# Mixer slots of a decoder layer: separate banks for P's two halves and for mix_in's transposes, second scores ahead of W_o's second half, copies between the pairs of scores and exps

**Profile.** One profiled execution on the slowest core, in us unless ns is written; L12 is line 12 of the kernel. 1 busy time (PEld: TensorE's weight loads), 2 busy tenths in 40 slices (PEclk: granted clock), 3 DMA queues, 4 the chain that ended last, 5 costly groups with the idle time before them and its releaser, 6 DMA issues.

```text
span 1619.6 us, 27981 instructions; the slowest of 8 cores (1600.4 to 1619.6 us)
## 1 busy us (share of the span) xinstructions
PE 1442.7 (89%) x8634; PEld 714.8 (44%) x8634; DVE 1013.6 (63%) x1880; ACT 789.0 (49%) x1795; POOL 511.8 (32%) x553
## 2 busy tenths in 40 slices
PE   1777989889889765999999999999999999999997
PEld 0444545444444432444444444444444444444453
DVE  4467675677787643765755755755755746756762
ACT  1456666667667542543543543533534534534521
POOL 1234233253353332332332332322322322322321
PEclk9989998899899777999999999999999999999999
DMA  9489353566843456942022022022031031022003
GB/s 271 164 184 194 74 105 71 107 136 118 164 94 57 76 83 126 176 94 52 1 53 52 1 57 49 1 65 40 1 72 33 1 79 27 0 56 36 9 15 53
DMA packets 38061, 123.40 MB, mean 76 GB/s; under 512 B 4795, under 2 KB 14233, under 8 KB 37578
## 3 DMA queue, kind: packets, MB, share of 16 engines
q0 software_dynamic: 21584, 53.84, 21.4%
q1 hardware_dynamic: 14720, 66.13, 15.3%
q10 hardware_dynamic: 1612, 1.63, 0.4%
HBM read 104.99 MB, written 54.24 MB: 98 GB/s over the span
## 4 chain that ended last, share of the span: by engine, by line
PE 45%; DVE 16%; issue 14%; ACT 12%; POOL 6%; DMA 4%; DVEq 1%; POOLq 1%; SPq 0%; ACTq 0%
PE ps L1566 19%; PE ps L1550 11%; DVE cc L1731 6%; ACT cc L1651 6%; POOL a_sb L1846 5%; PE ps L611 4%; PE ps L512 3%; DVE mx L986 3%; ACT cc L1658 2%; PE ps L561 2%; DMA y_prompt<-z 2%; DVE z L1055 1%; ACT z L834 1%; ACT xb L765 1%; DMA W_up<-w_in 1%
## 5 line engine op out<-in xcount | busy, mean ns | idle before, releaser
L1731 DVE SCALAR_TENSOR_TENSOR cc<-ps,cwb,cc 128x510 f32<-128x510 f32 x704 | 480.8, 744 | 198.2 <-ACT cc L1651 180.3
L1550 PE MATMUL ps<-xT,W_up 128*128 128x512 bf16 x2176 | 482.8, 380 | 31.8 <-DVE cc L1731 31.1
L1651 ACT ACTIVATE cc<-ps,cwb 128x510 f32<-128x510 f32 x352 | 257.3, 774 | 362.9 <-POOL a_sb L1846 245.6
L1846 POOL TENSOR_TENSOR a_sb<-cc,cc 128x510 bf16<-128x510 f32 x176 | 225.4, 1281 | 453.7 <-ACT cc L1658 427.5
L1550 PEld LDWEIGHTS ps<-xT,W_up 128*128 128x128 bf16 x2176 | 206.3, 98 | 302.8 <-issue 68.7
L1566 PE MATMUL ps<-W_dn,a_sb 128*128 128x512 bf16 (+1 forms) x1408 | 308.6, 379 | 0.0
L1566 PEld LDWEIGHTS ps<-W_dn,a_sb 128*128 128x128 bf16 (+1 forms) x1408 | 149.7, 107 | 146.5 <-issue 1.5
L1252 POOL TENSOR_TENSOR stat<-stat,mhalf 128x1 f32<-128x1 f32 (+1 forms) x103 | 69.0, 670 | 332.2 <-DVE stat L410 331.6
L795 ACT ACTIVATE P<-ps,nm 128x256 bf16<-128x256 f32 (+2 forms) x264 | 119.6, 463 | 97.4 <-DVE nm L988 67.3
L512 PE MATMUL ps<-xT,W_in 128*128 128x512 bf16 x576 | 149.4, 408 | 0.0
L1550 PE MATMUL ps<-xT,W_in 128*128 128x512 bf16 x640 | 141.8, 379 | 0.2 <-DVE cc L1731 0.2
(11 more groups left out here) (207 smaller groups left out, 1492.7 us busy)
## 6 DMA issues: line engine op xcount, KB each, us to landing
y_prompt<-z POOLq DMA_DIRECT2D x56, 512.0 KB, 5.3
x<-xp SPq DMA_DIRECT2D x32, 512.0 KB, 6.7
x_in<-y_prompt SPq DMA_DIRECT2D x28, 512.0 KB, 4.0
W_up<-w_up POOLq DMA_DIRECT2D x16, 384.0 KB, 6.0
W_dn<-w_down POOLq DMA_DIRECT2D x2, 2816.0 KB, 65.9
W_up<-w_in SPq DMA_DIRECT2D x8, 640.0 KB, 12.7
W_up<-w_o SPq DMA_DIRECT2D x8, 512.0 KB, 6.0
y_prompt<-z POOLq DMA_DIRECT2D x8, 504.0 KB, 5.6
```

The costliest lines, as they stand in the source:

```text
L1550: ins = pe.matmul(out=bank(t, bk), lhsT=up_weights(t, hv, j, c), rhs=t.x1nT[:, c, :], start=(c == 0), stop=(c == 7))
L1651: act.activation(out=t.cc[k % 2][hv][:, 0:WOUT], in_=bank(t, GV[k % 2][hv])[:, 2:512], func=AF.Identity, bias=t.cwb[:, ch, 3:4], scale=t.c ...
L1731: dve.scalar_tensor_tensor(out=c, in0=bank(t, GV[k % 2][hv])[:, i:i + WOUT], scalar=t.cwb[:, hv * NJ + j, i:i + 1], in1=c, op0=ALU.mult, o ...
L1846: pool.tensor_tensor(out=t.a_sb[:, j, 0:WOUT], in0=c[0][:, 0:WOUT], in1=c[1][:, 0:WOUT], op=ALU.mult).then_inc(s.a_mul, 1)
```

**Starting point.**

| | before |
|---|---|
| median of 3 runs, us | 1620.39 (1617.71 to 1820.71) |
| profiled execution, us | 1620.89, span 1619.6 on the slowest core |
| cores, us | 1600.4 to 1619.6 |
| busy over the span | PE 89%, VectorE 63%, ScalarE 49%, GpSimd 32% |
| 400 to 500 us (mixer): busy us of 100, PEclk | PE 87.19, VectorE 76.04, ScalarE 69.98, GpSimd 43.16, PEclk 0.93 |
| 800 to 900 us (FFN): busy us of 100, PEclk | PE 97.75, VectorE 58.97, ScalarE 42.84, GpSimd 28.37, PEclk 1.00 |
| GpSimd L1252, a power of one or two columns | 103 times, mean 670 ns |
| P's transposes, L561 | first at 85.5, last at 590.4 us |

**Computes.**

```python
# mixer of one decoder layer; D_MODEL 1024, 8 heads x 64, 2 kv heads, window 128, 33 blocks of 128 rows
h = rms_norm(x, g_pre_mix)
q, k, v, u = mixer_projection(h, w_in, b_in)
# attention over the band of 256 keys of a block
s = jnp.einsum('...qkgd,...skd->...kgqs', q, k) * SM_SCALE - slopes * dist      # masked to the window
m = jnp.maximum(jnp.max(s, axis=-1, keepdims=True), sink)
p = jnp.exp(s - m)
w = p / (jnp.sum(p, axis=-1, keepdims=True) + jnp.exp(sink - m))
attn = jnp.einsum('...kgqs,...skd->...qkgd', w, v)
# trailing means over 2/4/8/16 positions minus the token, times w_pool of the group
pool = multiscale_pool(u, 0, w_pool, pool_scale)
mix = jnp.concatenate([rms_norm(attn, g_attn_out), rms_norm(pool, g_pool_out)], axis=-1) @ w_o
x = x + rms_norm(mix, g_post_mix)
# then the conv FFN, which the change does not touch
...
```

**Modification.** P's two halves are transposed into two banks, 5 and 0, each with a semaphore for its copy; mix_in's transposes go to bank 6, behind the pooling product. TensorE does the second scores of block p+1 ahead of W_o's second half. ScalarE and VectorE copy P's halves (VectorE also mixT) between the first and the second pair of scores and exps. ScalarE does the second exps ahead of the square of the pooling product, and the square of W_o's second half behind that. VectorE does the second scores ahead of g_mean, and some of the differences ahead of attn.

```diff
+PTBS = (PTB, TRB)
...
     def pt(p, half):
         pe.wait_ge(s.probs, 8 * p + 4 * half + 4)
-        wait_bank(claim(PTB, s.pt_sb, 2 * p + half + 1))
+        wait_bank(claim(PTBS[half], s.pt0_sb if half == 0 else s.pt1_sb, p + 1))
         for n in range(8):
-            ins = pe.transpose(out=bank_bf(t, PTB)[:, n, :], in_=t.P[half][:, n // 2, (n % 2) * 128:(n % 2 + 1) * 128],
+            ins = pe.transpose(out=bank_bf(t, PTBS[half])[:, n, :], in_=t.P[half][:, n // 2, (n % 2) * 128:(n % 2 + 1) * 128],
                                identity=t.ident_b[:])
...
     # pv
-        pe.wait_ge(s.pt_sb, 2 * p + 2)
+        pe.wait_ge(s.pt0_sb, p + 1)
+        pe.wait_ge(s.pt1_sb, p + 1)
...
     def e_tr(p):
-        wait_bank(claim(TRB, s.mixT, p + 1))
+        wait_bank(claim(PVB, s.mixT, p + 1))
...
     # TensorE, slot p
         pv(p)
         sample(p)
+        if p + 1 < NSLOT:
+            qk(p + 1, 1)
         if p > 0:
             wo(p - 1, 1)
-        if p + 1 < NSLOT:
-            qk(p + 1, 1)
         pool_mm(p)
...
     # ScalarE, slot p
         if p + 1 < NSLOT:
-            exps(p + 1, 0, (0, 1))
+            exps(p + 1, 0, (0,))
         pt_evac(p)
+        if p + 1 < NSLOT:
+            exps(p + 1, 0, (1,))
         part(0)
...
         f_sq_attn(p)
+        if p + 1 < NSLOT:
+            exps(p + 1, 1, (0, 1))
+        f_sq_pool(p)
         if p > 0:
             g_sq(p - 1, 1)
-        f_sq_pool(p)
         if p + 1 < NSLOT:
-            exps(p + 1, 1, (0, 1))
             sink_exp(p + 1)
...
     # VectorE, slot p
         if p + 1 < NSLOT:
             score(p + 1, 0, 0)
-            score(p + 1, 0, 1)
         pt_evac(p)
         if p > 0:
             mixT(p - 1)
+        if p + 1 < NSLOT:
+            score(p + 1, 0, 1)
...
-        attn(p)
-        sample(p)
         if sn is not None and bi == 2:
             diff(sn, 0)
         if sn is not None and bi == 3:
             diff(sn, 1)
-            diff(sn, 2)
-        if p > 0:
-            g_mean(p - 1)
+        attn(p)
+        sample(p)
         if p + 1 < NSLOT:
             score(p + 1, 1, 0)
             score(p + 1, 1, 1)
             sink_diff(p + 1)
+        if sn is not None and bi == 3:
+            diff(sn, 2)
+        if p > 0:
+            g_mean(p - 1)
         f_mean(p)
         if p > 0:
             z_out(p - 1)
```

More of the change, by code:

```diff
@@ L160, in build_program @@
         s.qk = sem("qk")
-        s.pt_sb = sem("pt_sb")
+        s.pt0_sb = sem("pt0_sb")
+        s.pt1_sb = sem("pt1_sb")
         s.pt_tr = sem("pt_tr")
@@ L597, in e_tr @@
         pe.wait_ge(s.mix_p, p + 1)
-        wait_bank(claim(TRB, s.mixT, p + 1))
+        wait_bank(claim(PVB, s.mixT, p + 1))
         for c in range(8):
-            ins = pe.transpose(out=bank_bf(t, TRB)[:, c, :], in_=t.mix_in[p % 2][:, c * 128:(c + 1) * 128], identity=t.ident_b[:])
+            ins = pe.transpose(out=bank_bf(t, PVB)[:, c, :], in_=t.mix_in[p % 2][:, c * 128:(c + 1) * 128], identity=t.ident_b[:])
         ins.then_inc(s.g_tr, 1)
@@ L805, in pt_evac @@
             act.wait_ge(s.pv, p)
-        act.copy(out=t.PT[1][:], in_=bank_bf(t, PTB)).then_inc(s.pt_sb, 1)
+        act.copy(out=t.PT[1][:], in_=bank_bf(t, TRB)).then_inc(s.pt1_sb, 1)
     def f_sq_attn(p):
@@ L1006, in pt_evac @@
             dve.wait_ge(s.pv, p)
-        dve.tensor_copy(out=t.PT[0][:], in_=bank_bf(t, PTB)).then_inc(s.pt_sb, 1)
+        dve.tensor_copy(out=t.PT[0][:], in_=bank_bf(t, PTB)).then_inc(s.pt0_sb, 1)
     def attn(p):
@@ L1043, in mixT @@
             dve.wait_ge(s.wo_mm, 2 * p)
-        dve.tensor_copy(out=t.mixT[:], in_=bank_bf(t, TRB)).then_inc(s.mixT, 1)
+        dve.tensor_copy(out=t.mixT[:], in_=bank_bf(t, PVB)).then_inc(s.mixT, 1)
     def g_mean(p):
```

**Estimate beforehand.** The prediction took TensorE to nearly bound the 33 mixer slots, idling in short waits. It set +25 us for mix_in against -20 us for PT and -4 us in the last slots, near zero: 1622 us, range 1592 to 1646.

**After the run.** The edit cost 2.2% of the run time.

The changed kernel took 1657.72 us in the median against 1621.39 us of the kernel before in the same runs. The ratio is 1.0219, 95% interval 1.0172 to 1.0266: about 36 us slower. The profiled execution took 1659.91 us, with a span of 1658.7 us on the slowest core. One execution of the changed kernel took 1834.75 us, with four cores at a granted clock of 0.81 to 0.82, and one of the kernel before 1820.71 us; the ratio leaves such executions out.

The account below looks back on a forecast made before the run.

Parts of the forecast that it names:

- The waits that the change aims at would go: TensorE's waits in the mixer slots, 21.3 us for xT, 17.5 for PT, 22.1 before the next scores, would vanish.
- some 50: Gain in us over 33 slots from the three aimed-at waits, if nothing stood behind them.
- g_mean, the mean of z's squares, comes late and turns them into a wait for mix_in: In a slot, g_mean starts 5.3 to 5.6 us after P·V, so TensorE waits longer for mix_in before its transposes.
- A cost of 0.9 us a slot, 25 us in all: Longer wait before mix_in's transposes: about +0.9 us in 28 slots, +25 us.
- The forecast's own terms: Delay from P·V to mix_in's transposes: about 5.6 + 0.4 + 0.7 + 1.41 + 0.48, given as 8.7 us instead of 7.8.
- The waits for PT give back 20 us: TensorE's waits for PT before P's second half would go, about -20 us.
- The last slots, without projections, give back 4 us: The last slots without projections would gain about 0.8 us each, -4 us.
- Near zero: Sum of the mixer slots' gains and losses, giving 1622 us; within 2% had chance 0.70.
- +25 and -24: Mixer slots: +25 us for the longer mix_in wait, against -20 us of PT waits and -4 us in the last slots.
- The way named as the strongest to slower: Late mix_in holds all 33 slots at 1 us, clock drops, PT waits give nothing: 1655 us; slower by over 2%, 0.16.

Follow-up runs that it names:

- the kernels with the squares early: Changed kernel with ScalarE's and VectorE's tail of the slot put back, 1628.83 us; changed kernel with only ScalarE's squares put ahead of the second exps, 1593.60 us.

**Why the prediction was wrong.**

**The main cause.** In the changed kernel ScalarE makes the four second exps ahead of the squares of the pooling product and of W_o's second half. VectorE needs both squares for its means before it can go on, and everything that it still has to do in the slot (scaling z and mix_in, the copies of xT, PT and mixT, the next maxima) queues behind the means. With ScalarE's order alone put back, and all the rest of the change kept, the kernel took 1593.60 us instead of 1657.72. The time between the first and the last of mix_in's transposes fell from 533.2 to 466.6 us, so the late squares cost 64 us. About three quarters of that are TensorE's waits: in the means of six cores these fell from 111 to 59 us in the mixer. The rest is TensorE's busy time, 415 against 398 us, at a granted clock of 0.90 against 0.95. The gain that the rest of the change brings, 28 us against the kernel before, was buried under the late squares.

**The waits that the change aims at would go.** Right. TensorE had waited 21.3 us for xT, 17.5 us for PT and 22.1 us for P between 150 and 650 us; after, the first two are gone and the third is 4.5 us. They add to 60.9 us; the forecast's "some 50" was low, and it enters no term of its sum.

**g_mean, the mean of z's squares, comes late and turns them into a wait for mix_in.** Right, and this was the mechanism. The forecast put g_mean 5.3 to 5.6 us after P·V and mix_in's transposes 8.7 us after it. In a full slot they came 5.94 and 9.34 us after it, and TensorE's wait for mix_in rose from 8.9 to 84.7 us.

**A cost of 0.9 us a slot, 25 us in all.** Nearly right, somewhat low. The four full slots of one kind grew by 0.9 to 1.4 us; one of them went from 13.52 to 14.88 us. In that slot the missed part is on ScalarE, ahead of the four exps: one pair of the first exps (two of 0.47 us) now stands behind P's copy and pushes the copies and squares after it, so the square of attn began 2.11 us after P·V (404.21 against 402.10) instead of 1.26 us (384.75 against 383.49). The forecast's own terms add to 8.6 us and not 8.7, which changes nothing. In most slots with few projections mix_in alone held TensorE for 2.8 to 3.8 us, where the kernel before waited 1.1 to 1.5 us for xT, about 1 us for PT and 0.5 to 0.8 us at a time for P.

**The waits for PT give back 20 us.** This is the step that failed. It was credited as if nothing stood behind the wait, and the changed kernel got nothing for it. In the two traces the 17 slots in which the kernel before had waited for PT by more than 0.3 us grew by 1.2 us in the mean, and the 15 others by 1.1 us. The kernel before with only the banks separated shows where such a wait goes: 38.8 us of waiting for xT and PT were gone, but 35.5 us of waiting for mixT, VectorE's next copy, stood behind them instead of 1.1 us, and in the means of six cores all waits in the mixer rose from 74 to 84 us. That kernel was 12 us faster (1609.35 us) only because TensorE's busy time fell from 413 to 396 us, at a granted clock of 0.96 against 0.92. In the changed kernel all waits of TensorE between 150 and 650 us sum to 105.8 us against 71.4 us in the kernel before, the FFN's start not counted. Those 34 us are nearly the whole loss.

**The last slots, without projections, give back 4 us.** This failed too. The last four took 66.1 us together instead of 60.3: they lost 6 us, with 3.8 to 5.8 us of waiting for mix_in ahead of each one's transposes. The 28 slots ahead of them lost 31 us, where the forecast had 25 less 20.

**"Near zero", 1622 us, range 1592 to 1646.** Wrong: +25 and -24 were netted as if they were independent, and only the first came, as 31 us. The way named as the strongest to slower (mix_in holds every slot, the PT waits give nothing back, 1655 us) is what came, at a chance of 0.16 for slower by over 2%. It blamed part of the loss on the clock. That played little: in the means of six cores TensorE's busy time in the mixer was 415 us against 413 and its waits 111 us against 74, and full slots at a granted clock of 1.00 in both kernels were longer too.

**A rival that fell.** I took the scaling of z (1.41 us) and its power ahead of mix_in's for what held the transposes. With that chain moved behind mix_in's the kernel took 1659.22 us, no better. TensorE's wait for mix_in fell to 34.5 us, and waits for mixT, v and z of 66.1 us stood in its place: VectorE was now idle for the pooling square, 45.3 us, which is behind the same exps. So this order of VectorE's work was not the cause. Which of the two squares counts for more was not separated; moving both is what was run.

**TensorE's order was not harmless either.** With the banks separate and only the second scores ahead of W_o's second half the kernel took 1642.01 us, 33 us more than with the banks alone. W_o's second half and its square came later while VectorE still put g_mean ahead of the second maxima: in a full slot it stood still for 2.54 us ahead of g_mean, against 1.71 us in the kernel before. VectorE's new order cures that: between the kernels with the squares early it was worth 35 us (1628.83 to 1593.60).

The Trainium skill, page "Perfetto Trace Analysis", section "Identifying Performance Opportunities", says that the same gap repeating on the engine that should be saturated can mean too few buffers for the next tile. The traces agree for a part: more banks removed the repeated gaps for xT and PT, 38.8 us, though other waits took their place. The repeated gap of 1.7 to 3.8 us before mix_in's transposes in the changed kernel was of another kind: in one full slot ScalarE had read the bank out by 410.62 and VectorE's half of mix_in came at 411.09, and putting ScalarE's squares back ahead of the exps cut TensorE's wait for mix_in from 84.7 to 22.5 us.

**What to carry to other kernels.**

When several engines with fixed lists form a loop from slot to slot, follow the engine that has a long tail of work behind one wait (here VectorE behind its means) and ask when its last input is ready; on the engine that makes the input, put the small producer (a square of 0.6 us) ahead of the block of work that has slack (four exps: with the squares first TensorE waited 17.5 us for P instead of 4.5, and 62 us less for mix_in). A wait removed from TensorE is only worth what the next wait behind it leaves, and a gain on one arc of a loop must not be netted against a loss on another. When a kernel does get faster, split the time into waits and busy time before explaining it: here the separate banks gained 12 us with more waiting than before. A change of several orders that loses as a whole should be taken apart: one of its parts cost 64 us, and without it the same change gained 28.

**What the runs showed of the hardware.**

The granted clock of TensorE moved with the orders, though its work was the same: in the mixer, in the means of six cores, it was 0.92 in the kernel before, 0.96 with the separate banks alone and 0.95 with ScalarE's squares put back, and TensorE's busy time was 413, 396 and 398 us. A mean between the levels comes from stretches at 1.2 GHz among those at 2.4 GHz. In the kernel before the granted clock was 0.57 from 407 to 411 us; from 403 to 407 us TensorE had been busy for 2.0 us of the 4. What in each order kept such stretches away was not separated.

One more thing had its part in the slots, in the kernel before as well: VectorE's small operation on two SBUF tiles of 128x2 (the negated maximum) takes 161 ns in the median, but up to 1523 ns; it took 1.21 us in the rows below, while GpSimd makes its window sums. In the kernel with ScalarE's order put back:

```profile
395.49 1.20 POOL L1300 TENSOR_TENSOR win<-uT 128x527 f32<-128x527 f32 x1
395.50 1.21 DVE L993 SCALAR_TENSOR_TENSOR nm<-mx,nsink 128x2 f32<-128x2 f32 x1
396.64 0.68 DVE L1012 COPY PT<-ps 128x1024 bf16<-128x1024 bf16 x1
```

VectorE's operation ends with GpSimd's, and the copy of PT starts a microsecond late. The Trainium skill, page "SBUF — State Buffer", section "Who interferes with whom", says that a VectorE instruction with two SBUF inputs contends with a GpSimd instruction that reads SBUF. The trace agrees by these rows: 1.21 us beside GpSimd's sum, against 161 ns in the median.
